# Hybrid decoder step: state pairs of the sample beside three prompt heads, their product in two column groups

## The diff under test

The 32 pairs are dealt 11, 11 and 10 to heads 1, 2 and 3, so that some calls of `side` do two pairs and none run behind head 3. The product of the queries with the state writes its two halves `d` to two groups of 32 output partitions, and VectorE adds the two groups at the start of the sample head's normalisation. SyncE issues all state stores ahead of the last head's output, and the reads for the output projection behind it.

```diff
@@ normalise_head
             s = st_m[0:n, :]
-            den = bank[0:n, MD:MD + 1]
+            dlink(nc.vector.tensor_copy(both, bank[n:2 * n, 0:MD + 1]))
+            nc.vector.tensor_tensor(out=both, in0=bank[0:n, 0:MD + 1], in1=both, op=ALU.add).then_inc(done, 1)
+            dve.wait_ge(done, g + 1)
+            den = both[:, MD:MD + 1]
...
-            ins = nc.vector.tensor_scalar(out, bank[0:n, 0:MD], s[:, 1:2], None, ALU.mult)
-            ins.then_inc(done, 1)
-            dve.wait_ge(done, g + 1)
+            dlink(nc.vector.tensor_scalar(out, both[:, 0:MD], s[:, 1:2], None, ALU.mult))
...
+        both = rows_of(part(xl_free, 7176, [MD + 1]), R)
@@ sync_states
-                if p == HB - NB + 1:
-                    sync_y_early(sp)
@@ tensor_mlstm_s
-                    last = nc.tensor.matmul(S_OUT[0:R, 0:MD + 1], q_spr[:, 2 * h + d, b * R:(b + 1) * R], ct[p % 2][:, d, :],
-                                            start=False, stop=b == NB - 1 and d == 1)
+                    last = nc.tensor.matmul(S_OUT[d * R:(d + 1) * R, 0:MD + 1], q_spr[:, 2 * h + d, b * R:(b + 1) * R],
+                                            ct[p % 2][:, d, :], start=b == 0 and d == 1, stop=b == NB - 1)
@@ beside_head
-            assert NB == 2 * MT
+            share = [0] + [HB // (H - 1) + (i < HB % (H - 1)) for i in range(H - 1)]
+            left = [share[h] * (k + 1) // (2 * MT) - share[h] * k // (2 * MT) for k in range(2 * MT)]
+
             def side(part):
                 if h:
-                    next(pairs)
+                    for _ in range(left.pop()):
+                        next(pairs)
@@ the program of SyncE
                 if h:
                     sync_states(sp, h - 1)
+                if h == H - 1:
+                    sync_states(sp, h)
                 sync_mlstm_out(sp, h)
...
-            sync_states(sp, H - 1)
+            sync_y_early(sp)
             sync_states_end(sp)
```

## The program it belongs to

```python
# sample: one chunk of L = 4 tokens; C is (8, 4, 256, 256)
s = jnp.einsum('bhtd,bhsd->bhts', q, k) * w_intra
num = jnp.einsum('bhts,bhsd->bhtd', s, v) + a_inter[..., None] * jnp.einsum('bhed,bhtd->bhte', C, q)
den = jnp.sum(s, axis=-1) + a_inter * jnp.einsum('bhd,bhtd->bht', n, q)
h = num / jnp.maximum(jnp.abs(den), jnp.exp(-m_t))[..., None]
C_new = a[..., None, None] * C + jnp.einsum('bhs,bhse,bhsd->bhed', w_s, v, k)
n_new = a[..., None] * n + jnp.einsum('bhs,bhsd->bhd', w_s, k)
...
# then, prompt and sample alike: normalise h per head, gate it, and
mix = jnp.concatenate([m_out * jax.nn.silu(m_gate), ...], axis=-1)
y = x + rms_norm(mix @ w_out, g_post)
```

## Where the time went without the edit

| what | value |
|---|---|
| median of 3 runs | 1709.67 us (1703.33 to 1718.68) |
| profiled execution | 1718.85 us, span 1717.2 us |
| busy in the span | PE 1563.0 us (91%), DVE 736.5 (43%), ACT 542.9 (32%), POOL 678.8 (40%) |
| 41 us of head 2 (1371 to 1412) | PE 36.56 us busy, DVE 27.17, ACT 18.29; granted clock 0.87 |
| 20 us behind the last head (1453 to 1473) | PE 14.38 us busy, DVE 9.34, ACT 4.08; granted clock 0.91 |
| 18 us after that (1473 to 1491) | PE 10.87 us busy, DVE 12.88, ACT 9.57; granted clock 0.81 |

### Its profile

How to read it: one execution, slowest core, us unless ns; L and a number is a source line. 1 busy time by engine, 2 the same in 40 slices (tenths; PEclk the granted TensorE clock), 3 DMA queues, 4 the chain that set the end, 5 groups by cost and what they waited for, 6 DMA issues and landing times.

```text
span 1717.2 us, 20956 instructions
## 1 busy us (share of the span) xinstructions
PE 1563.0 (91%) x7694; PEld 1169.3 (68%) x7694; DVE 736.5 (43%) x1494; ACT 542.9 (32%) x859; POOL 678.8 (40%) x446
## 2 busy tenths in 40 slices
PE   6899999999999999999899999999555888799994
PEld 4677776577789777777667776677333555577773
DVE  6500010079800356685376557723027666410224
ACT  5522222312222243323333333333223443321221
POOL 2655542133333576575455455523201111133341
PEclk8999999999999999999999999999756889999997
DMA  6545541223333678676445555433841454822222
GB/s 211 171 117 145 154 130 50 65 74 114 105 94 100 209 226 266 186 224 194 170 131 168 161 178 151 147 98 112 297 111 45 154 175 133 300 83 77 86 86 104
DMA packets 137822, 249.08 MB, mean 145 GB/s; under 512 B 26526, under 2 KB 59410, under 8 KB 134446
## 3 DMA queue, kind: packets, MB, share of 16 engines
q10 hardware_dynamic: 66928, 122.86, 22.9%
q1 hardware_dynamic: 54162, 73.09, 13.2%
q0 software_dynamic: 16640, 51.92, 10.5%
HBM read 204.15 MB, written 43.66 MB: 144 GB/s over the span
## 4 chain that ended last, share of the span: by engine, by line
PE 77%; DVE 9%; DMA 4%; ACT 4%; issue 2%; POOL 1%; ACTq 1%; SPq 0%; DVEq 0%; POOLq 0%
PE acc L457 15%; PE acc L458 14%; PE acc L459 14%; PE acc L445 4%; PE acc L446 4%; PE acc L453 3%; PE acc L455 3%; PE acc L454 3%; PE ps_c L2275 2%; PE ps_a L1840 1%; PE acc L2249 1%; PE ps_a L1312 1%; POOL w_lo L408 1%; ACT z_tile L500 1%; PE ps_c L1393 1%
## 5 line engine op out<-in xcount | busy, mean ns | idle before, releaser
L408 POOL TENSOR_TENSOR w_lo<-w_raw,w_hi 128x1024 fp32r<-128x1024 f32 (+1 forms) x200 | 468.6, 2343 | 749.5 <-ACT w_hi L404 749.3
L457 PE MATMUL acc<-w_hi,x_hi 128*128 128x512 f32 (+1 forms) x1216 | 474.3, 390 | 3.6 <-POOL w_lo L408 1.9
L459 PE MATMUL acc<-w_hi,x_lo 128*128 128x512 f32 (+1 forms) x1216 | 464.5, 382 | 0.0
L458 PE MATMUL acc<-w_lo,x_hi 128*128 128x512 f32 (+1 forms) x1216 | 464.4, 382 | 0.0
L404 ACT CAST w_hi<-w_raw 128x1024 fp32r<-128x1024 f32 (+1 forms) x200 | 204.3, 1021 | 721.9 <-PE acc L446 678.6
L457 PEld LDWEIGHTS acc<-w_hi,x_hi 128*128 128x128 f32 x1216 | 229.6, 189 | 68.9 <-issue 19.3
L459 PEld LDWEIGHTS acc<-w_hi,x_lo 128*128 128x128 f32 x1216 | 229.2, 188 | 44.7
L458 PEld LDWEIGHTS acc<-w_lo,x_hi 128*128 128x128 f32 x1216 | 229.6, 189 | 41.7 <-issue 0.7
L445 PE MATMUL acc<-w_hi,x_hi 128*64 128x512 f32 (+1 forms) x368 | 141.5, 386 | 0.0
L446 PE MATMUL acc<-w_lo,x_hi 128*64 128x512 f32 (+1 forms) x368 | 141.0, 384 | 0.0
L453 PE MATMUL acc<-x_hi,w_hi 128*128 128x512 f32 x256 | 105.7, 413 | 0.0
(11 more groups left out here) (496 smaller groups left out, 1996.0 us busy)
## 6 DMA issues: line engine op xcount, KB each, us to landing
w_raw<-in_w_in ACTq DMA_DIRECT2D x136, 512.0 KB, 3.8
w_raw<-in_w_out ACTq DMA_DIRECT2D x32, 512.0 KB, 3.6
z_prompt<-z_tile ACTq DMA_DIRECT2D x52, 256.0 KB, 2.6
arena<-z_prompt SPq DMA_DIRECT2D x4, 2088.0 KB, 10.6
w_raw<-in_w_mem_kv ACTq DMA_DIRECT2D x16, 512.0 KB, 4.1
arena<-q_sample POOLq DMA_DIRECT2D x32, 256.0 KB, 4.2
w_raw<-in_w_in ACTq DMA_DIRECT2D x16, 300.0 KB, 3.0
x_in<-in_x_prompt SPq DMA_DIRECT2D x4, 1024.0 KB, 5.3
```

The lines of the kernel that those rows point to most:

```text
L408: nc.gpsimd.tensor_tensor(out=w_lo[:, c % 2, :, 0:w], in0=w_raw[:, c % RAWS, :, 0:w], in1=w_hi[:, c % 2, :, 0:w].bitcast(F32), op=ALU.subt ...
L457: nc.tensor.matmul(acc[m][:, 0:w], xh, wh, start=first, stop=False)
L458: nc.tensor.matmul(acc[m][:, 0:w], xh, wl, start=False, stop=False)
L459: last = nc.tensor.matmul(acc[m][:, 0:w], xl, wh, start=False, stop=end)
```

## On the chip

The kernel now needs 1.4% more time.

| | before | after |
|---|---|---|
| median, first series | 1712.39 us | 1734.74 us (1729.79 to 1737.74) |
| ratio to before, 95% interval | | 1.0139 (1.01 to 1.0179) |
| second series, same kernel again | 1708.28 us | 1732.08 us, ratio 1.0116 (1.0069 to 1.0164) |
| span of the profiled execution | 1717.2 us | 1735.8 us |

The change makes the kernel slower by 20 to 24 us, 1.2% to 1.4%. The forecast was 1722 us, slower.

What follows compares the result with a forecast made beforehand. It took a ring of TensorE and ScalarE, 2.40 us from product to product, to bound each pair. Heads ending 23 us later less 10 us won behind them gave 13 us slower, 1722 us, range 1702 to 1740.

Steps and rivals of the forecast that it cites:

- Product: State product in each pair: two column groups overlap for a quarter, about 0.25 us a pair; the other 24 pairs win 6 us.
- Added pairs: Eight pairs moved from behind the last head to beside the heads cost 8 x 2.15 = 17 us there.
- Boundaries: Sample-head ends in mid prompt head: TensorE waits for normalisation and n update, some 4 us, three times, 12 us lost.
- The three terms: Added pairs, product and boundaries in the heads, together making the last head end about 23 us later.
- Tail: Last head to first output matmul: 28 us instead of 37.7, 10 us won, with awaited stores landing 17 us behind the head.
- The rival: Groups wholly side by side, small stores pass the reads, output 20 us behind the head: about 1703 us; no separate chance.

## Looking back

### Why the prediction was right in direction and too small in size

The forecast was 13 us slower, from heads that end 23 us later and a tail (from the last head's store to the first output matmul) that wins 10. Measured were 20 to 24 us, in the profile 30 later in the heads and 7 won in the tail. Slower by over 1%, which came, had the chance 0.40, below the 0.50 of within 1%.

**The main cause of the slowdown: work that was moved beside the heads costs there about what it cost behind them, and takes three sample-head boundaries with it into the middle of a prompt head, while the tail it left has its own minimum.** A kernel that has only the two column groups takes 1699.05 us, so the sharing of the pairs alone costs 29 to 33 us by the ratios. In the profiles the heads of the changed kernel take 46 us more than that kernel's and the tail 6 less; these are single executions, some 6 to 10 us further apart than the medians. Most of the 46 lies in the pair stretches, from a head's first scores to its first numerator product: 67.1 us there, 104.0 in this profile, 100.9 on average of three profiles with the same heads. With the bulk of the sample's normalisation moved out of mid-head, behind the prompt head's pairs, they were 82.4 (82.8 in a second kernel that does so), so the boundaries are 18.5 us of the average, and the remaining 15.3 (82.4 less 67.1) are the eight added pairs, 1.9 us each. The other 9 of the 46 lie between the last pair of a head and the first scores of the next; 2.7 of them are in the ends of the heads (below), and what makes the rest no run took apart.

**Product: right in kind, too small.** I let the two groups overlap for a quarter of the product of queries and state, 0.25 us a pair. The trace has 0.63 us instead of 1.06 at the high clock, 0.43 less, and 1.07 instead of 1.92 at the low one; alone, the two groups took 12.3 us from the stretches of 24 pairs, where the forecast had 6 (by the total times, 1699.05 against 1709.14 us, it is 0.2 to 0.4 us a pair, which the quarter still meets). The Trainium skill's page TensorEngine Tiling (Array Packing), section Key Properties, states that different tiles can load weights and multiply in parallel; the trace agrees, with 0.63 us where 1.06 stood.

**Added pairs: right.** 17 us was forecast for eight pairs beside the heads, 15.3 is what the runs leave for them; behind the last head, in the kernel with two groups alone, the eight took 16.7. The ring of TensorE and ScalarE that bounds a pair (product, turn, copy, next product) is 1.98 us beside a head and behind it alike.

**Boundaries: right in kind, undersized.** The sum had 12 us for three places where TensorE waits for VectorE's normalisation and n update in the middle of a prompt head; 18.5 were measured. The delay itself was sized well: from the last product of one sample head to the first of the next it is 6.56, 6.49 and 6.49 us, against a ring 13.6 more, of which 9.7 is idle TensorE. With the normalisation moved out these are 2.73, 2.92 and 2.77, 11.1 less. The other 7 of the 18.5 are not in these steps. What the term left out is the clock: behind all three waits TensorE's granted clock is 0.50, the lower of its two levels (1.2 and 2.4 GHz), where in heads 1 and 2 it was 1.00 ahead of them. In head 1 update, product and turn took 0.77, 1.07 and 1.11 us instead of 0.47, 0.63 and 0.66. Some of the 7 is no boundary's: at the start of head 1, ahead of the boundary, the clock was low for longer in this profile, and the fourth product came 15.16 us behind the first scores instead of 12.62.

**Luck in the heads' sum.** The three terms gave 17 - 6 + 12 = 23 us, the profiles give 15.3 - 12.3 + 18.5 = 21.5. In them the product and the boundaries were each undersized by some 6 us, on opposite sides, and the two errors cancel. What takes the heads from 21.5 to 30 was in no term: the ends, 3.5 us, another 2.3 between a head's store and the next first scores, and 3.1 by which this profile's pair stretches lie above the average.

**The ends of the heads, from the first numerator product to the store: not in the sum.** Without a sample's normalisation there in heads 1 and 2, ScalarE reaches the gates earlier against VectorE, and GpSimd's gate products fall on VectorE's small operations in front of the head's numerators. This is VectorE in head 1, kernel after:

```profile
1362.99 1.15 DVE L1908 TENSOR_SCALAR between<-between 128x4 f32<-128x4 f32 x1
1364.17 0.17 DVE L1909 TENSOR_TENSOR between<-between 128x4 f32<-128x4 f32 x1
1364.37 2.20 DVE L1910 TENSOR_TENSOR between<-between,keep_m 128x4 f32<-128x4 f32 x1
```

And GpSimd:

```profile
1361.76 2.35 POOL L1872 TENSOR_TENSOR between<-between 128x1024 f32<-128x1024 f32 x1 [57.72 <-ACT between L1981]
1364.19 2.35 POOL L1875 TENSOR_TENSOR between<-between,arena 128x1024 f32<-128x1024 f32 x1
```

Operations on 128 x 4 elements that take 0.17 us last until GpSimd's end, 1.15 and 2.20 us. TensorE then waits 2.5 us in heads 1 and 2 for the scaled numerators. Before, the same operation took 0.17 us, and the blocked one (the variance, L1924) stood behind the numerators, so TensorE had no such wait:

```profile
1358.57 0.17 DVE L1910 TENSOR_TENSOR between<-between,keep_m 128x4 f32<-128x4 f32 x1
...
1362.53 1.98 DVE L1924 TENSOR_SCALAR between<-between 128x4 f32<-128x4 f32 x1
```

The ends are 3.5 us longer in all, 1.2 in each of heads 1 and 2; the 1.0 in head 3, which still has a sample's normalisation, TensorE does not wait for. The Trainium skill's page SBUF — State Buffer, section Terms, states that VectorE and GpSimd arbitrate for one pair of ports, which one of them holds for a whole instruction while the other is blocked; the rows of the kernel after agree, with 2.20 us.

**Tail: 7.3 us won, 10 forecast.** The output started 30.3 us behind the last head, not 28. The reads of the mixed rows went out 3.7 us behind the head's store, as forecast, and the sample's small store behind them landed at 19 us, not 17. Eight pairs that took 18.3 us before left the tail, but store, reads and turns, which ran under them, are exposed now. With the small stores issued ahead of the reads the tail was 24.5 us, so 5.8 of it is that order.

**The rival.** The way to 1703 us had two conditions. The first, that the two groups run wholly side by side, nearly came true (0.43 of 0.5 us a pair). The second, that the small stores pass the reads, did not (12.2 us to landing), and the boundaries and the heads' ends took more than the first gave. Its own terms also add up to about 1707, not 1703: 8 x 1.9 - 24 x 0.5 + 12 = 15 us later in the heads, and 17.7 won behind them.

What stays open: how much of the 18.5 us is the wait and how much the clock behind it (the 11.1 and 7 above part them only roughly), and what the change would be worth with a normalisation that neither stands in mid-head nor gives its time back at the ends. The kernel that moved it gave back 9.6 us there, and in total time it was not clear of the changed one (1727.66 us against 1732.08 and 1734.74).

### What to carry to other kernels

Moving a tail under earlier work can pay only where the earlier work leaves idle time on the engines that set the tail's ring, and only down to what else must follow. Here eight pairs took 15.3 us beside the heads and 16.7 behind them, and when they left the tail, 18.3 us of it, it shortened by 7. When work is dealt out unevenly, look where its own phase boundaries fall: a normalisation that lay beside other products made TensorE wait nowhere there, and cost some 6 us in mid-stream. A change of two parts should be timed in parts: one of these alone made the kernel 10 us faster.

### What the runs showed of the hardware

- Two matmuls with 32 output columns each, sent to two groups of 32 output partitions of one PSUM bank, took 0.63 us together instead of 1.06 in the same group (257 columns, fp32), and 1.07 instead of 1.92 at the low clock.
- Behind 3.6 us of idle TensorE, in heads 1 and 2, the granted clock was 0.50 instead of 1.00, and update, product and turn in head 1 took 0.77, 1.07 and 1.11 us instead of 0.47, 0.63 and 0.66.
- A VectorE operation on 128 x 4 elements took 2.20 us instead of 0.17 while GpSimd multiplied 128 x 1024.
- A store of 128 KB issued behind five reads of 1 MB in one DMA queue landed after 12.2 us instead of 3.6.
